# Linear attention: A's halves split and moved before the keys' transposes, outputs one step later; keys' scaling and transposes one tile later

**Profile.** How to read it: one execution, slowest core, us unless ns; L and a number is a source line. 1 busy time by engine, 2 the same in 40 slices (tenths; PEclk the granted TensorE clock), 3 DMA queues, 4 the chain that set the end, 5 groups by cost and what they waited for, 6 DMA issues and landing times.

```text
span 3152.0 us, 54975 instructions; the slowest of 8 cores (3130.6 to 3152.0 us)
## 1 busy us (share of the span) xinstructions
PE 2941.8 (93%) x19248; PEld 1585.7 (50%) x19248; DVE 1249.7 (40%) x2306; ACT 1382.7 (44%) x2434; POOL 407.6 (13%) x739
## 2 busy tenths in 40 slices
PE   5799887999999999999998888799999999999999
PEld 1455544666544444444445664466654444444444
DVE  1444564444233433222243667444433343322222
ACT  1443557888721232301133656788872123230110
POOL 0211231000011111101100223100001111110110
PEclk8799999999999999999999999999999999999999
DMA  8633120010235657735551012000023555773542
GB/s 216 184 81 108 41 61 21 11 26 8 35 54 96 132 101 149 137 96 111 79 172 41 15 28 61 21 13 23 9 35 55 102 125 107 155 128 104 83 68 94
DMA packets 119322, 250.93 MB, mean 80 GB/s; under 512 B 10682, under 2 KB 31437, under 8 KB 118797
## 3 DMA queue, kind: packets, MB, share of 16 engines
q0 software_dynamic: 67024, 131.23, 25.3%
q1 hardware_dynamic: 52030, 116.19, 11.5%
HBM read 324.06 MB, written 37.75 MB: 115 GB/s over the span
## 4 chain that ended last, share of the span: by engine, by line
PE 81%; ACT 7%; DVE 4%; issue 4%; DMA 2%; SPq 1%; POOL 1%; DVEq 0%; ACTq 0%; POOLq 0%
PE ps L1590 10%; PE ps L1532 9%; PE ps L1525 9%; PE ps L1229 7%; PE ps L1372 7%; PE ps L1379 7%; PE ps L1213 6%; PE ps L699 4%; PE ps L1433 4%; PE ps L1347 4%; PE ps L670 3%; PE ps L1013 3%; ACT sb_arenaB L1220 3%; PE ps L895 2%; SPq L178 1%
## 5 line engine op out<-in xcount | busy, mean ns | idle before, releaser
L1220 ACT ACTIVATE sb_arenaB<-ps 128x1024 bf16<-128x1024 f32 x576 | 567.4, 1023 | 70.4 <-PE ps L1213 62.7
L1229 PEld LDWEIGHTS ps<-sb_arenaB 128*128 128x128 bf16 x4608 | 300.2, 97 | 154.3 <-issue 46.4
L1229 PE MATMUL ps<-sb_arenaB 128*128 128x129 bf16 x4608 | 353.7, 219 | 16.2 <-ACT sb_arenaB L1220 13.3
L1536 ACT ACTIVATE sb_arenaB<-ps 128x512 f32<-128x512 f32 x176 | 104.6, 595 | 564.8 <-PE ps L1525 564.1
L1532 PE MATMUL ps<-sb_hxT,sb_wbuf 128*128 128x512 bf16 x1408 | 333.9, 380 | 3.3 <-DMA sb_wbuf<-wfi 3.3
L1525 PE MATMUL ps<-sb_hxT,sb_wbuf 128*128 128x512 bf16 x1408 | 333.0, 379 | 0.0
L1590 PE MATMUL ps<-sb_arenaB,sb_arenaA 128*128 128x512 bf16 x1408 | 311.3, 383 | 0.0
L1537 DVE TENSOR_TENSOR sb_arenaA<-ps,sb_arenaB 128x512 bf16<-128x512 f32 x176 | 121.5, 692 | 454.1 <-PE ps L1532 451.4
L1213 PE MATMUL ps<-sb_arenaB 128*128 128x512 bf16 x1008 | 298.9, 379 | 0.2
L1379 PE MATMUL ps<-sb_arenaA,sb_wbuf 128*128 128x512 bf16 x1024 | 241.9, 379 | 0.0
L1372 PE MATMUL ps<-sb_hxT,sb_wbuf 128*128 128x512 bf16 x1024 | 241.9, 379 | 0.0
(11 more groups left out here) (226 smaller groups left out, 3851.2 us busy)
## 6 DMA issues: line engine op xcount, KB each, us to landing
sb_wbuf<-wfi POOLq DMA_DIRECT2D x176, 256.0 KB, 4.5
sb_wbuf<-wb POOLq DMA_DIRECT2D x104, 256.0 KB, 4.0
sb_arenaA<-x SPq DMA_DIRECT2D x48, 512.0 KB, 8.4
out<-sb_arenaA SPq DMA_DIRECT2D x32, 512.0 KB, 3.5
sb_arenaA<-out SPq DMA_DIRECT2D x32, 512.0 KB, 3.9
out<-sb_arenaA POOLq DMA_DIRECT2D x32, 512.0 KB, 4.4
sb_arenaB<-wfo POOLq DMA_DIRECT2D x22, 512.0 KB, 7.9
sb_arenaA<-w_ada SPq DMA_DIRECT2D x8, 1024.0 KB, 6.7
```

What stands on the lines that cost most here:

```text
L1220: S.op("act", lambda e: e.activation(out=PT, in_=pS, func=AF.Exp, scale=ATT_SCALE, bias=-ATT_SHIFT), reads=pS_ks, writes=[PT_k])
L1229: last = e.matmul(oAll[:, sub, 0:129], lhsT=PT[:, x, sub * 128:(sub + 1) * 128], rhs=Vt[:, j, g, 0:129], start=(j == 0 and sub % 2 == 0), ...
```

**Old kernel.**

| | before |
|---|---|
| time, median of 3 runs | 3152.47 us (3151.55 to 3381.12) |
| profiled execution | 3153.29 us |
| its span, slowest core | 3152.0 us |
| TensorE busy | 2941.8 us (93%) |
| ScalarE busy | 1382.7 us (44%) |
| VectorE busy | 1249.7 us (40%) |
| GpSimd busy | 407.6 us (13%) |
| granted TensorE clock, slowest core | 0.977 |

**Task.**

```python
def gla_chunked(q, k, v, log_a, s0):         # once forwards, once on flipped inputs
    b = jnp.cumsum(log_a..., axis=2)         # within-chunk cumulative log decay
    qe = qc * jnp.exp(b)
    ke = kc * jnp.exp(-b)
    a_intra = jnp.where(mask, einsum('bnthk,bnshk->bnhts', qe, ke), 0.0)
    o_intra = einsum('bnhts,bnshv->bnthv', a_intra, vc)
    # scan over chunks:  o = qe_c @ state ; state = state * dl_c + kd_c^T v_c
...
go = rms_norm(gla_o, gla_norm_g) * jax.nn.silu(gla_g)
...
k_x = apply_rope(rms_norm(ak, k_norm_g), cos, sin)   # softmax attention's keys; queries alike
```

**Change tried.**

`amat` takes the direction and is issued in two halves: direction 0 after the first pair of value tiles, ahead of the next chunk's decay matmuls, direction 1 after the second pair; `ktrans` comes last. The outputs of a scan step come two steps behind their update, and their transposes three, with 20 steps in place of 19; the rings of scaled states have three buffers in place of two. In the preparation, scaling (`[3]`) comes two tiles behind the projection and the transposes (`[4]`) three, with one more buffer of rotary sums and one more iteration. `pqn` still has three buffers, two of them at another place in memory.

```diff
-    SFr, SBr = (Ring([... for i in range(2)]) for n_ in ("SFr", "SBr"))
+    SFr, SBr = (Ring([... for i in range(3)]) for n_ in ("SFr", "SBr"))
...
-            def amat():
+            def amat(dr_):
                 dst = hs.AT[:, c * 512:(c + 1) * 512]
-                for dr in range(2):
+                for dr in (dr_,):
...
-                return [(qproj, 1.75)] + pre_ + z_ + [(kproj, 1.75), (gvproj(0), 1.9)] + b_ + [(gvproj(2), 1.9), (ktrans, 0.5), (amat, 1.0)]
+                return [(qproj, 1.75)] + pre_ + z_ + [(kproj, 1.75), (gvproj(0), 1.9), (lambda: amat(0), 0.5)] + b_ + [(gvproj(2), 1.9), (lambda: amat(1), 0.5), (ktrans, 0.5)]
...
-            for t in range(0, 19):
+            for t in range(0, 20):
                 def f(t=t):
                     if t <= 16:
                         upd(t)
-                    if 9 <= t - 1 <= 16:
-                        omm(t - 1)
                     if 9 <= t - 2 <= 16:
-                        otr(t - 2)
-                items.append((f, 0.6 if t < 9 else 1.2))
+                        omm(t - 2)
+                    if 9 <= t - 3 <= 16:
+                        otr(t - 3)
+                items.append((f, 0.6 if t < 10 else 1.2))
...
-        pt1_r, offA = AA.ring(offA, 2, [128, 512], F32, "pt1")
+        pt1_r, offA = AA.ring(offA, 3, [128, 512], F32, "pt1")
...
-        pqn_r, offA = AA.ring(offA, 3, [128, 512], BF16, "pqn")
+        pqn_a, offA = AA.ring(offA, 1, [128, 512], BF16, "pqn")
+        pqn_b, _ = AB.ring(15604, 2, [128, 512], BF16, "pqnb")
+        pqn_r = Ring(pqn_a.items + pqn_b.items)
...
-        for n in range(len(tl_) + 2):
+        for n in range(len(tl_) + 3):
...
                 if 1 <= n <= len(tl_):
                     tl_[n - 1][2]()
-                    tl_[n - 1][3]()
+                if 2 <= n <= len(tl_) + 1:
+                    tl_[n - 2][3]()
                 if n < len(tl_):
                     tl_[n][1]()
-                if n >= 2:
-                    tl_[n - 2][4]()
+                if n >= 3:
+                    tl_[n - 3][4]()
```

More of the change, by code:

```diff
@@ L402, in build @@
     wlr_buf = (sb("wlr", [128, KT, 64], BF16), Tk("wlr"))
-    SFr, SBr = (Ring([(sb("%s%d" % (n_, i), [128, 256], BF16), Tk("%s%d" % (n_, i))) for i in range(2)]) for n_ in ("SFr", "SBr"))
+    SFr, SBr = (Ring([(sb("%s%d" % (n_, i), [128, 256], BF16), Tk("%s%d" % (n_, i))) for i in range(3)]) for n_ in ("SFr", "SBr"))
     goo_r = Ring([(sb("goo%d" % i, [128, 2, 256], BF16), Tk("goo%d" % i)) for i in range(2)])
@@ L1115, in build @@
         main = []
-        for n in range(len(tl_) + 2):
+        assert off <= 15604, off
+        for n in range(len(tl_) + 3):
             def it(n=n):
```

**After the run.** The edit saved 0.98% of the run time.

The profiled execution took 3123.01 us, with a span of 3122.0 us. The ratio to the kernel before is 0.9902 (95% interval 0.9879 to 0.9924), which is 31 us of 3152 (24 to 38). The metric is the slowest core, and in the profiled run of before core 1 was 11 us over the median of all cores.

A forecast was written before the change was run, and what follows sets the result against it. TensorE was taken as the bound, but not wholly, held up by three chains through other engines. 15 + 9 + 7 + 3 - 4 = 30 us off 3152 gave 3122 us, between 3098 and 3148 us 8 times in 10.

The forecast's parts named there:

- Outputs, 15 us: Scan's output matmuls (L807) wait 19.7 us for GpSimd's scaled state; outputs two steps behind take off about 15 us.
- Scaling one tile later, 9 us: Preparation: later scaling takes VectorE's wait for GpSimd's addition off the key transposes' chain, about 9 of 14.2 us.
- A's halves, 7 us: Second half of A (L727): 7 of 22.8 us of waiting come off; the rest moves.
- Clock, 3 us: Projection after A's wait and stretch before attention: TensorE's clock gives an estimated 3 us back.
- Added iteration and step, 4 us against: Preparation's extra iteration and scan's extra step before attention cost about 2 us per batch element, 4 us in all.
- the prediction's strongest rival: A's wait moves whole to the bank's next user, eight scans each pay some 1.5 us drain; about 3164 us.

**Why the time was predicted right and its sum was not.**

The main cause of the measured outcome is that the scan's output matmuls come one step later. With this alone the kernel took 0.9938 of the time before (0.9920 to 0.9955), 19.5 us of the 31 that the whole change gave, and TensorE's wait for GpSimd's scaled states went from 19.7 us to nothing. The second cause is the later scaling of the prepared keys, 8.5 us by itself and some 6 us beside the rest. Splitting A, which stands first in the change's name, adds nothing to the other two: without it the mean span of the eight cores is 3115.1 us, with it 3114.6.

The prediction said 3122 us; the profiled run took 3123.01. Its sum was 15 (outputs) + 9 (scaling) + 7 (A) - 4 (one iteration and one scan step more) = 27 us of waiting, and 3 us of TensorE's clock, 30 us in all. In the stages that the change touches (heads 2 to 4 of the linear attention, keys and first queries, both batch elements) TensorE waited 91.7 us before and 68.1 us after, 23.6 us less, and was busy 6.9 us less with the same matmuls, 501.7 to 494.8 us. Point by point:

1. Outputs, 15 us: mechanism and size were right for the waiting. With this part alone TensorE waited 16.0 us less in these stages. It came about otherwise than in the sum: the prediction left 4.7 us of the wait for GpSimd in steps close together at the drain, and nothing of it was left; but the outputs' transposes wait longer, 8 us in place of 1. The clock came on top: 3.8 us less busy time in all. In one head's stage of the second batch element the whole change saved 6.5 us on one core, of which 3.3 us were TensorE's busy time, at a granted clock of 1.00 against 0.95; the part alone brought that stage, by the median of the cores, from 64.1 to 57.7 us. In the second element's heads together it saved 17.1 us and in the first queries' preparation 5.6 us; in the first element's heads it lost 4.4 us, because TensorE was busy longer there, at a granted clock of 0.97 on most cores against 1.00.

2. Scaling one tile later, 9 us: the size was right, by a path that was half named. With this part alone TensorE waited 10.0 us less. The transposes' wait for the scaling fell only from 14.2 to 11.1 us. The outputs' waits for GpSimd and for VectorE fell by 5.2 us besides, because VectorE stood 2.7 us instead of 9.4 us waiting for the rotary addition, and the scan's work behind the scaling in the queue moved up. The gain is in the keys' preparation (110.5 to 101.1 us). The Trainium skill states, in "PSUM — Partial Sum Buffer", section "Engine vs sequencer instructions", that the queues of ScalarE, VectorE and GpSimd are strictly first in, first out; this trace agrees, as the scan's outputs, which depend on no rotary addition, waited those 5.2 us less once the scaling stopped waiting for one.

3. A's halves, 7 us: right for A by itself and wrong in the sum. The prediction had seen that A's second half waits not for the keys' copy, as the view said, but for the outputs' bank, that the ring would come round to that bank at the next user after the same 0.9 us of work, and that most of the wait would move. Alone on the old kernel the split took 7.9 us off TensorE's waits and 10.5 us off the mean span. But beside the outputs and the scaling it took 3.1 us off the waits (71.2 to 68.1) and nothing off the time. There A's wait fell from 25 us to 2, while the query projections' wait rose from 2 to 14 us and those of three other users of the ring by 6 us. The trace after shows the moved wait: VectorE lets go of the bank at 1821.78, the projection starts at 1821.93, after 1.73 us. This is the step of the sum that failed: it added up the three parts' waits as if each could be taken out whatever the others did. Alone they took out 16.0 + 10.0 + 7.9 = 33.9 us, together 23.6.

4. Clock, 3 us: too small. TensorE was busy 6.9 us less in these stages. The time at the lower level, taken as (1 - granted clock) times span, mean of the eight cores, went from 59.3 to 52.6 us in the profiled runs. Most of it belongs to the outputs (52.3 us with them alone in the profiled run, 53.9 to 56.2 in three more), so it isn't a term beside theirs. The row that the term rested on, a projection of 3.57 us right after A's wait, was of one core: on five others that projection took 1.89 us after the same wait. The Trainium skill describes a like pattern in "TensorE: Matmul & The Clock Gate", section "A second HAM failure mode: psum-queue depth-cycling": short idle times of TensorE while it goes round PSUM banks let its clock alternate between its two levels. The stage with 0.95 before and 1.00 after fits that.

5. Added iteration and step, 4 us against: not to be seen as a net cost. With the scaling alone, which has the added iteration, the first queries took 49.6 us as before; with the outputs alone, which have the added step, 44.0 us. The drain that the prediction's strongest rival charged to each scan, with an end at about 3164 us, did not show either; its other half, that A's wait moves on, came nearly true.

So the forecast met the measured time because 27 us of waiting were 3.4 us too many, parts that don't add up, less a charge that wasn't there, and 3 us of clock 3.9 us too few. That is the sum's luck and not a reading. The metric helped as well: it counts the slowest core, which before stood 11 us over the median of the cores, and by the mean span the change gave 26 to 28 us.

Why A brings nothing beside the outputs is only partly settled. The runs show two things. First, in the second element's heads the split took 2.7 us off TensorE's waits beside the other two parts, and TensorE was busy 4.1 us longer: five of eight cores kept the granted clock of 1.00 there without the split, two with it. Against the outputs alone it was the same, 2.4 us less waiting and 5.8 us more busy time. Why the clock fell more often with the split is open. Second, freeing one bank passes the wait on. When VectorE copied the outputs out at once (and their normalisation was left out), the projections' wait went from 13.9 to 0.5 us, the wait of the keys' transposes for the values' banks came up from 3.2 to 14.3 us, and the heads' stages became 2.8 and 0.7 us shorter. This fits a chunk's end that is paced by ScalarE's queue (two exponentials of 1.02 us, values' copies of 0.58, squares and statistics, keys' copy of 0.99), whoever needs a bank from it first. A kernel with less work on ScalarE there, and nothing else changed, was not run, so this stays argued.

**What to carry to other kernels.**

Where several matmuls share a ring of banks, a wait for a bank belongs to the engine that empties it and not to the matmul that shows it: before moving that matmul, count who comes round to the same bank next and how much work lies between. If it is as much as before, expect most of the wait to move: here 18 of 23.5 us came back at other users of the ring.

A dependency that crosses three engines (VectorE, GpSimd, TensorE) can be worth one more step of distance, as here; give it the buffer that this takes. And where a change has parts, take one away as well as trying each alone: the parts alone added up to 42 us of mean span here, together they gave 28.

**What the runs showed of the hardware that was not expected.**

An earlier release can cost more than it frees. With the squares on a copy in place of the bank (and the outputs' normalisation left out) ScalarE had the same instructions, but its queue stood 17.4 us for VectorE in the second element's preparation, and both preparations together grew by 29 us.

And a TensorE wait of some 2 us can be paid twice, but need not be. In the old kernel, after A's wait of 2.05 us, the projection on one core took 3.57 us for its eight matmuls and the next one 1.90 us, which is the lower of the clock's two levels (1.2 GHz) against the upper (2.4 GHz). On another core, in the same execution and after the same wait, it took 1.89 us (core 1, then core 2):

```profile
394.97 3.57 PE L670 MATMUL ps<-sb_hxT,sb_wbuf 128*128 128x512 bf16 x8
398.47 0.41 PE L637 MATMUL ps<-sb_up_bf,sb_arenaB 17*128 17x128 bf16 x8
398.81 1.90 PE L670 MATMUL ps<-sb_hxT,sb_wbuf 128*128 128x512 bf16 x8
```

```profile
387.76 0.38 PE L727 MATMUL ps<-sb_arenaB 128*128 128x128 bf16 x4 [2.05 <-ACT sb_arenaB L716]
...
389.08 1.89 PE L670 MATMUL ps<-sb_hxT,sb_wbuf 128*128 128x512 bf16 x8
```

So a change of a few us in these stages can come from the clock of one execution, while TensorE's waits repeat from core to core within some tenths of a us (21.8 to 21.9 us on all eight in the second element's heads without A's split, where the busy time lay between 150 and 154 us).
